# A mixer's slots reordered, output projections moved closer, the last norm by halves, softmax division on POOL

## The chip, the cores and the metric

The kernel runs on the 8 cores of one Trainium2 chip. Every core does the same program on its own request (one prompt of 2048 tokens and 16 sampled tokens). The metric is device time of the slowest core in microseconds (us), the median of several runs.

## The reference

One layer of a decoder, d_model 1024, d_ff 2816:

```
h = LN1(alpha*h + 0.5 * swiglu(h, ffn1))
h = LN2(alpha*h + (sig(ga)*(A @ w_attn_out) + sig(gb)*(R @ w_ret_out)) @ w_o)
h = LN3(alpha*h + 0.5 * swiglu(h, ffn2))
```

A is sliding-window attention (window 128, 8 heads of 64 with 2 KV heads, a relative bias and a sink for each head), computed for a block of 128 queries against the block itself and the one before: p = exp(s - m) / (sum exp(s - m) + exp(sink - m)), o = p v. R is retention: 4 heads of 128, rotary q and k, in chunks of 128 tokens: out = (q k^T * decay) v + q S, and the state S = gamma^128 S + k^T v; then a norm for each head and a swish gate gr. All of q, k, v, gr, ga and gb are projections of h. The sampled tokens go the same way, with cached keys and values and an old state.

## The kernel before

The tokens are 17 tiles (16 of 128 prompt tokens and one of 16 sampled tokens) in five groups of 512, 512, 512, 256 and 272. Activations are kept transposed in bf16 (hT). The five engines run hand-written instruction lists (pe_prog, act_prog, dve_prog, pool_prog, sp_prog) and meet by semaphores; each engine and each DMA queue takes its list in order, so the order of the calls in these functions is the order of the work.

The stages are FFN1 (110 "units" of 16 matmuls each, lines 780 to 804, then the down projection with a norm for each tile), the mixer, the gates with the output projections, and FFN2 like FFN1. A unit computes two 128-column blocks for one group and takes one of four pairs of PSUM banks. At the very start SP loads seven small constants, while POOL loads the first weights and xT; after unit 2 TensorE makes two small matmuls for the bias (lines 1080 to 1083).

**The mixer** is a loop of 16 slots, one for each prompt tile s (line 1094 for TensorE, 1266 for ACT, 1590 for DVE, 663 for POOL, 527 for SP). In slot s TensorE does the scores of tile s into PSUM banks 0 to 3; the transposed q and ka projections of later tiles (pe_ct, banks 4 and 5, as CT_SLOT lists them; none after slot 11); PV of s-2; then from hT the projections vr (bank 2), q and k (banks 0 and 1), gr (bank 3) and v (bank 4), and between them U (k^T v, bank 6) and rs and ro of the retention of s-1 (bank 7). From slot 8 on it also applies two old states of sampled tokens a slot (pe_state, line 982). The scores use banks 0 to 3 again, so those of the next slot wait until the rotary, vr and sgr have read them (lines 868 to 870), and the projections wait until DVE has taken the scores out (d_E, line 922).

ACT copies the scores (E), does the exponentials head by head, tanh of gr (act_tg), and moves vr, v, the state (Sb) and outputs out of PSUM. DVE merges the two halves of the scores (L1404), adds the bias (L1408), takes the maximum (L1411, L1413), divides (dve_P, L1483), masks the transposed P twice (L1449, L1450), does the rotary products (L1442, L1443), the retention mask (scm), the state (S), the gate (sgr, L1488) and the statistics of the head norm (stats, gn, gn2). POOL adds the rotary halves (L681, L682), takes roots (L698), and makes Sg (L693) and r (L706). SP transposes qk, r and P by DMA (lines 503 to 518) and loads tables and old states.

**Gates and projections** follow one list, order_gates (line 760), which all engines walk: 40 gates (24 matmuls of 512, 256 or 272 columns each); after the gates of WO_AT an output projection with norm for a tile (16 matmuls, PSUM banks 4 and 5), then the remaining ones after every third of the first 16 FFN2 units. Unit 16 needs all tiles normed, transposed and back in hT (line 788). Its norm is split: statistics at once, the rest after the next gate or unit.

**The last norm** (dve_ln, line 1365) waits for both halves of a tile's down projection, adds the residual, takes statistics, gets the root from POOL (L600) and is stored by SP (line 479).

## Time and profile before

| What | us |
|---|---|
| three runs, median (lowest, highest) | 1524.64 (1524.18, 1524.67) |
| the profiled execution, its own time | 1526.24 |
| its span on core 0, the slowest (others 1511.6 to 1518.4) | 1524.7 |
| TensorE busy (share of the span) | 1410.4 (93%) |
| DVE busy | 702.4 (46%) |
| ACT busy | 347.9 (23%) |
| POOL busy | 288.3 (19%) |
| the chain that ended last: TensorE / DVE / issue / DMA | 85% / 9% / 2% / 2% |

The span runs from the first to the last instruction on the slowest core; what lies around it is 1.5 us. L12 is line 12 of the kernel. Engines are PE (TensorE matmul), PEld (its weight loads), DVE, ACT, POOL and SP. A matmul's end is modelled, so the difference between two starts says more than a length. A bracket after an instruction gives the idle time of its engine just before it and what ended it.

### The profile page before, as it was taken

What the parts mean: (1) busy time and instruction counts of PE and PEld (TensorE: products, weight loads), DVE (VectorE), ACT (ScalarE), POOL (GpSimd) and SP (SyncE); (2) the same over time, 40 slices, a digit from 0 to 9 for tenths busy, and PEclk for the clock granted to TensorE, in tenths of its full rate; (3) what the DMA queues carried; (4) which work ended last, traced back from release to release, by engine and by line L of the source; (5) the groups of instructions that cost most, each with busy time, mean ns of one, the idle gap of its engine ahead of it and who ended that gap; (6) DMA issues with size and microseconds to landing.
All of it is one profiled execution on the core that took longest, in us unless ns stands there. A gap on an engine that the chain in (4) does not pass through costs nothing.

```text
span 1524.7 us, 21933 instructions; the slowest of 8 cores (1511.6 to 1524.7 us)
## 1 busy us (share of the span) xinstructions
PE 1410.4 (93%) x7759; PEld 738.6 (48%) x7759; DVE 702.4 (46%) x1165; ACT 347.9 (23%) x859; POOL 288.3 (19%) x312
## 2 busy tenths in 40 slices
PE   5999999999999877787789999999899999999996
PEld 2555555554444433344344444654555555544442
DVE  0222212225455687888674466665222222235554
ACT  1111111111111554555442222222111111100000
POOL 2010001001121142333234222220111111011111
PEclk9999999999999998999789999999999999999998
DMA  9393235114998244333229723372645546132221
GB/s 153 64 164 63 49 63 83 56 30 116 183 170 184 48 61 62 61 71 69 64 53 163 162 82 98 105 178 65 117 89 110 117 111 139 53 116 99 111 110 56
DMA packets 122763, 150.54 MB, mean 99 GB/s; under 512 B 81912, under 2 KB 85760, under 8 KB 122368
## 3 DMA queue, kind: packets, MB, share of 16 engines
q1 hardware_dynamic: 105632, 95.09, 24.1%
q0 software_dynamic: 17024, 54.05, 21.7%
q8 instruction: 64, 1.05, 0.3%
q14 instruction: 43, 0.35, 0.1%
HBM read 154.20 MB, written 32.09 MB: 122 GB/s over the span
## 4 chain that ended last, share of the span: by engine, by line
PE 85%; DVE 9%; issue 2%; DMA 2%; ACT 1%; POOL 0%; DVEq 0%; POOLq 0%; ACTq 0%; SPq 0%
PE ps L802 40%; PE ps L821 21%; PE ps L1043 4%; PE ps L934 4%; PE ps L927 3%; PE ps L1007 3%; PE ps L1012 3%; PE ps L1023 2%; PE ps L1028 1%; DVE E L1404 1%; PE ps L991 1%; DMA hT<-xT 1%; DVE PTm L1450 1%; PE ps L941 1%; DVE PTm L1449 1%
## 5 line engine op out<-in xcount | busy, mean ns | idle before, releaser
L802 PE MATMUL ps<-hT,wup 128*128 128x512 bf16 (+2 forms) x3520 | 620.1, 339 | 24.9 <-DMA hT<-xT 17.8
L802 PEld LDWEIGHTS ps<-hT,wup 128*128 128x128 bf16 x3520 | 345.4, 98 | 298.6 <-issue 29.0
L1362 DVE TENSOR_TENSOR actT<-sg,ps 128x512 bf16<-128x512 f32 (+2 forms) x220 | 128.5, 584 | 457.4 <-ACT sg L1153 457.0
L821 PE MATMUL ps<-wdn,actT 128*128 128x512 bf16 (+1 forms) x1496 | 323.8, 379 | 3.8 <-DVE actT L1362 2.5
L821 PEld LDWEIGHTS ps<-wdn,actT 128*128 128x128 bf16 (+1 forms) x1496 | 145.1, 97 | 182.4 <-issue 6.9
L1153 ACT ACTIVATE sg<-ps 128x512 f32<-128x512 f32 (+2 forms) x220 | 113.3, 515 | 507.3 <-PE ps L802 505.9
L600 POOL TENSOR_TENSOR mvt<-mvt,cst 128x1 f32<-128x1 f32 x51 | 59.0, 1157 | 478.2 <-DVE mvt L1380 478.2
L1373 DVE SCALAR_TENSOR_TENSOR xr<-ps,xr 128x1024 f32<-128x1024 f32 (+1 forms) x34 | 41.6, 1224 | 129.5 <-PE ps L821 129.5
L927 PE MATMUL ps<-w1b,hT 128*128 128x512 bf16 x128 | 44.9, 514 | 33.7 <-DVE E L1404 33.7
L718 POOL TENSOR_TENSOR mT<-ma,tb 128x512 bf16<-128x512 f32 (+2 forms) x40 | 51.3, 1284 | 101.2 <-DVE tb L1500 83.9
L934 PE MATMUL ps<-w1b,hT 128*128 128x512 bf16 x256 | 65.0, 412 | 0.0
L1007 PE MATMUL ps<-hT,gw 128*128 128x512 bf16 (+2 forms) x320 | 62.4, 338 | 0.9 <-ACT vtok L1224 0.9
L1012 PE MATMUL ps<-hT,gw 128*128 128x512 bf16 (+2 forms) x320 | 62.4, 338 | 0.6 <-ACT tb L1239 0.6
L1043 PE MATMUL ps<-wo,mT 128*128 128x512 bf16 (+1 forms) x272 | 61.5, 379 | 0.0
L587 POOL DMA_DIRECT2D wup<-f1u x22 | 12.0, 556 | 220.5 <-PE ps L802 219.7
L1391 DVE SCALAR_TENSOR_TENSOR xr<-xr,mvt,lnb 128x1024 f32<-128x1024 f32 (+1 forms) x34 | 43.7, 1284 | 18.3 <-POOL mvt L600 18.3
L645 POOL TENSOR_TENSOR stS<-stS,cst 128x512 f32<-128x512 f32 x16 | 16.6, 1038 | 181.4 <-DMA stS<-st 165.6
L1161 ACT CAST hb<-xr 128x1024 bf16<-128x1024 f32 (+1 forms) x17 | 17.8, 1045 | 142.9 <-DVE xr L1391 107.8
L1188 ACT ACTIVATE E<-E,sm 128x128 f32<-128x128 f32 x128 | 49.6, 395 | 3.1 <-DVE sm L1416 3.0
L1496 DVE SCALAR_TENSOR_TENSOR ma<-ta,ps 128x512 f32<-128x512 f32 (+2 forms) x40 | 23.3, 582 | 52.9 <-PE ps L1023 33.2
L681 POOL TENSOR_TENSOR qk<-rA,rB 128x512 bf16<-128x512 f32 x16 | 20.3, 1270 | 141.0 <-DVE rB L1443 141.0
L1376 DVE BATCH_NORM_STATS2 stt<-xr 128x6 f32<-128x512 f32 (+1 forms) x68 | 43.7, 684 | 3.5
(170 smaller groups left out, 1268.0 us busy)
## 6 DMA issues: line engine op xcount, KB each, us to landing
wup<-f1u POOLq DMA_DIRECT2D x22, 512.0 KB, 7.5
wup<-f2u POOLq DMA_DIRECT2D x22, 512.0 KB, 5.6
xr<-xp SPq DMA_DIRECT2D x16, 512.0 KB, 4.2
res<-xr SPq DMA_DIRECT2D x16, 512.0 KB, 6.6
xm<-res SPq DMA_DIRECT2D x16, 512.0 KB, 3.4
res<-xm SPq DMA_DIRECT2D x16, 512.0 KB, 2.7
xr<-res SPq DMA_DIRECT2D x16, 512.0 KB, 3.4
yp<-xr SPq DMA_DIRECT2D x16, 512.0 KB, 2.6
```

Of the source, the lines that this page charges most:

```text
L600: e.tensor_tensor(out=mvt[:, 3:4], in0=mvt[:, 2:3], in1=cst[:, C_MH:C_MH + 1], op=ALU.pow).then_inc(sem("g_rstd"), 1)
L718: e.tensor_tensor(out=mT[g][:, dt, 0:n], in0=ma[v % 2][:, 0:n], in1=tb[v % 2][:, 0:n], op=ALU.add).then_inc(sem("g_m"), 1)
L802: ins = e.matmul(ps[:, b + half, 0:n], lhsT=wup[(j + 2) % 6][:, kc, half, :], rhs=hT[g][:, kc, :], start=(kc == 0), stop=(kc == 7))
L821: ins = e.matmul(ps[0:n, 2 * (i % 3) + dh, :], lhsT=actT[g][:, j, lc:lc + n], rhs=wdn[:, j, dh * 512:(dh + 1) * 512], start=(j == 0), stop ...
L927: ins = e.matmul(ps[:, 2, :], lhsT=hT[g][:, kc, lc:lc + 128], rhs=w1b[:, kc, 1152:1664], start=(kc == 0), stop=(kc == 7))
L934: ins = e.matmul(ps[:, b, :], lhsT=hT[g][:, kc, lc:lc + 128], rhs=w1b[:, kc, 128 + b * 512:640 + b * 512], start=(kc == 0), stop=(kc == 7))
L1007: ins = e.matmul(ps[:, 0, 0:n], lhsT=gw[dt][:, kc, :], rhs=hT[g][:, kc, :], start=(kc == 0), stop=(kc == 7))
L1012: ins = e.matmul(ps[:, 1, 0:n], lhsT=gw[dt][:, 8 + kc, :], rhs=hT[g][:, kc, :], start=(kc == 0), stop=(kc == 7))
L1043: ins = e.matmul(ps[0:n, 4 + dh, :], lhsT=mT[g][:, kc, lc:lc + n], rhs=wo[:, kc, dh * 512:(dh + 1) * 512], start=(kc == 0), stop=(kc == 7))
L1153: e.activation(out=sg[u % 3][:, 0:n], in_=ps[:, 2 * pair_of(f, u), 0:n], func=AF.Silu).then_inc(sem("a_silu"), 1)
L1188: e.activation(out=E[s % 2][:, h, :], in_=E[s % 2][:, h, :], func=AF.Exp, bias=sm[:, s % 2, 1, h:h + 1], accum_out=sm[:, s % 2, 2, h:h + 1])
L1362: e.tensor_tensor(out=actT[g][:, j, :], in0=sg[u % 3][:, 0:n], in1=ps[:, 2 * pair_of(f, u) + 1, 0:n], op=ALU.mult).then_inc(sem("d_act"), 1)
```

## The change

It reorders the calls of the mixer on each engine; moves the division of the softmax from DVE to POOL (pool_P) and the transposition of P from a DMA to TensorE (pe_PT, into PSUM bank 5, which the masks then read); takes the negated maximum in the reduction; puts 14 instead of 13 output projections among the gates; splits the norm and the store of the last tile in halves; lets SP's constant loads wait for the first activations, and moves the two bias matmuls behind unit 6. Cut to its core:

```diff
-WO_AT = [11, 13, 15, 17, 19, 21, 23, 26, 29, 31, 34, 37, 39]
+WO_AT = [11, 13, 15, 17, 19, 21, 23, 25, 27, 29, 31, 33, 36, 39]
...
         def sp_prog(e):
+            e.wait_ge(sem("ld_xT0"), 32)
             e.dma_start(out=cst[:], in_=consts_d).then_inc(sem("ld_set"), 16)
...
+                if stage == 2 and i == NT - 1:
+                    for dh in range(2):
+                        e.wait_ge(sem("d_last"), dh + 1)
+                        e.dma_start(out=yp[c0:c0 + n, dh * 512:dh * 512 + 512], in_=xr(stage, i)[:, dh * 512:dh * 512 + 512]
+                                    ).then_inc(sem("st_last"), 16)
+                    continue
...
-                if s >= 1:
-                    sp_PT(e, s - 1)
...
                 if s >= 2:
                     pool_gn(e, s - 2)
-                    pool_Sg(e, s - 2)
+                if s >= 1:
+                    pool_P(e, s - 1)
                 if s >= 2:
                     pool_r(e, s - 2)
...
                 e.tensor_tensor(out=qk[s % 2][:, :, 64:128], in0=rA[:, :, 1, :], in1=rB[:, :, 0, :], op=ALU.add).then_inc(sem("g_rot"), 1)
+                if s >= 1:
+                    pool_Sg(e, s - 1)
...
             pool_gn(e, 14)
-            pool_Sg(e, 14)
+            pool_P(e, 15)
...
+        def pool_P(e, s):
+            e.wait_ge(sem("d_rec"), s + 1)
+            if s:
+                e.wait_ge(sem("p_PT"), s)
+            e.tensor_tensor(out=Pb[:], in0=E[s % 2][:], in1=sm[:, s % 2, 0, :].unsqueeze(2).to_broadcast([128, 8, 128]), op=ALU.mult
+                            ).then_inc(sem("d_P"), 1)
...
+                    if f == 1 and i == NT - 1 and dh == 0:
+                        ins.then_inc(sem("p_last"), 1)
...
+        def pe_PT(e, k):
+            e.wait_ge(sem("d_P"), k + 1)
+            e.wait_ge(sem("a_ct"), ct_until(min(k + 1, 15)))
+            if k == SMP_SLOT + 1:
+                e.wait_ge(sem("a_sqT"), 1)
+            if k == 0:
+                e.wait_ge(sem("t_hT"), 16 * NT)
+            for i in range(8):
+                ins = e.transpose(out=psT16[5][:, i * 128:(i + 1) * 128], in_=Pb[:, i, :], identity=identb[:])
+            ins.then_inc(sem("p_PT"), 1)
...
-            for u in range(3):
+            for u in range(7):
                 pe_unit(e, 0, u)
 
             e.wait_ge(sem("ld_set"), 16 * 7)
+            e.wait_ge(sem("d_act"), 4)
...
             for s in range(16):
                 pe_scores(e, s)
+                if s >= 2:
+                    pe_ro(e, s - 2)
+                if s == SMP_SLOT + 2:
+                    pe_sampled_qkT(e)
                 for _ in CT_SLOT[s]:
                     pe_ct(e, nct)
                     nct += 1
                 if s >= 2:
                     pe_PV(e, s - 2)
+                pe_proj_qk(e, s)
+                if s >= 1:
+                    pe_rs(e, s - 1)
                 pe_proj_vr(e, s)
+                if s >= ST_SLOT:
+                    pe_state(e, 2 * (s - ST_SLOT))
+                pe_proj_gr(e, s)
                 if s >= 1:
                     pe_U(e, s - 1)
-                    pe_rs(e, s - 1)
-                if s >= ST_SLOT:
-                    pe_state(e, 2 * (s - ST_SLOT))
-                pe_proj_qk(e, s)
+                    pe_PT(e, s - 1)
                 if s >= ST_SLOT:
                     pe_state(e, 2 * (s - ST_SLOT) + 1)
-                pe_proj_gr(e, s)
-                if s >= 1:
-                    pe_ro(e, s - 1)
                 pe_proj_v(e, s)
...
+            pe_ro(e, 14)
...
             for h in range(8):
-                if h == 7:
+                if h == 4:
+                    act_vr(e, s)
+                    if s >= 2:
+                        act_Sb(e, s - 1)
                     act_tg(e, s)
...
-                act_vr(e, s)
                 act_exp(e, s)
                 act_v(e, s)
-                if s >= 1:
-                    act_Sb(e, s)
...
+        def dve_last(e, own):
...
+            for dh in range(2):
+                c = slice(dh * 512, dh * 512 + 512)
+                if dh == 0:
+                    e.wait_ge(sem("p_last"), 1)
+                else:
+                    e.wait_ge(sem("p_dn"), 2 * NT)
+                own.done(e.scalar_tensor_tensor(out=h[:, c], in0=ps[:, 2 * (i % 3) + dh, :], scalar=CS, in1=h[:, c], op0=ALU.mult, op1=ALU.add))
+                own.wait()
+                own.done(e.bn_stats(out=stt[:, dh, :], in_=h[:, c]))
...
+            for dh in range(2):
+                c = slice(dh * 512, dh * 512 + 512)
+                e.scalar_tensor_tensor(out=h[:, c], in0=h[:, c], scalar=mvt[:, 3:4], in1=lnw[1][:, c], op0=ALU.mult, op1=ALU.add
+                                       ).then_inc(sem("d_last"), 1)
...
-            own.done(e.tensor_reduce(out=q[:, 0, :], in_=x[:], axis=AX.X, op=ALU.max))
-            own.wait()
-            own.done(e.tensor_tensor(out=q[:, 0, :], in0=q[:, 0, :], in1=sinkb[:], op=ALU.max))
-            own.wait()
-            e.tensor_tensor(out=q[:, 4, :], in0=sinkb[:], in1=q[:, 0, :], op=ALU.subtract)
-            e.tensor_scalar(out=q[:, 1, :], in0=q[:, 0, :], scalar1=-1.0, scalar2=None, op0=ALU.mult).then_inc(sem("d_max"), 1)
+
+            own.done(e.tensor_reduce(out=q[:, 0, :], in_=x[:], axis=AX.X, op=ALU.max, negate=True))
+            own.wait()
+            own.done(e.tensor_tensor(out=q[:, 1, :], in0=q[:, 0, :], in1=nsink[:], op=ALU.min))
+            own.wait()
+            e.tensor_tensor(out=q[:, 4, :], in0=sinkb[:], in1=q[:, 1, :], op=ALU.add).then_inc(sem("d_max"), 1)
...
-            e.wait_ge(sem("t_PT"), 16 * (k + 1))
+            e.wait_ge(sem("p_PT"), k + 1)
...
+            pt = psT16[5].rearrange("p (h q) -> p h q", q=128)
+            e.tensor_tensor(out=PTm[:, 0, :, :], in0=pt, in1=trib[:, 0, :].unsqueeze(1).to_broadcast([128, 8, 128]), op=ALU.mult)
...
             for s in range(16):
                 if s >= 2:
-                    dve_gn(e, s - 2, own)
+                    dve_stats(e, s - 2, own)
                 if s >= 1:
                     dve_rec(e, s - 1, own)
+                if s >= 2:
+                    dve_gn(e, s - 2, own)
                 dve_E(e, s, own)
+                dve_rot(e, s)
                 if s >= 1:
-                    dve_P(e, s - 1)
                     dve_scm(e, s - 1)
-                dve_rot(e, s)
+                    dve_S(e, s - 1)
                 dve_sgr(e, s)
                 if s >= 1:
-                    dve_S(e, s - 1)
                     dve_PT(e, s - 1)
-                    dve_stats(e, s - 1, own)
```

Beside this the waits are set for the new order (the projections' wait for d_E goes with q and k; ro, scm and Sb wait for the retention matmuls of the slot before), ACT does the first seven units ahead of the bias copies, DVE four units ahead of its setup, and the tail after slot 15 puts rs ahead of U and adds the last transposition after gate 1.

## Rows read from the trace of the kernel before

**Rows 1.** Busy time by stretch: us, busy us of each engine (instructions), granted clock, DMA share, GB/s
```profile
900.60:1013.30 112.70, 107.25 (x690) 65.68 (x689) 71.02 (x114) 28.06 (x58) 34.40 (x36) 1.00 0.49 120
1072.05:1085.92 13.87, 7.48 (x66) 6.06 (x65) 6.84 (x11) 2.47 (x5) 1.68 (x3) 0.92 0.43 72
```

**Rows 2.** The same view: slots 2-7, 8-11, 12-15, then slots 9 and 12 alone
```profile
538.27:647.93 109.66, 83.11 (x482) 41.04 (x482) 88.07 (x159) 57.09 (x190) 38.09 (x32) 0.89 0.38 62
647.93:717.68 69.75, 55.72 (x392) 33.54 (x392) 55.60 (x106) 37.57 (x128) 23.18 (x21) 0.95 0.34 76
717.68:793.50 75.82, 57.75 (x332) 32.59 (x333) 52.05 (x93) 33.23 (x121) 22.50 (x20) 0.77 0.26 55
666.10:682.82 16.72, 13.71 (x104) 8.30 (x100) 13.89 (x27) 10.25 (x34) 5.79 (x6) 1.00 0.35 79
717.68:739.18 21.50, 15.86 (x84) 8.81 (x84) 13.95 (x27) 8.91 (x32) 6.15 (x6) 0.75 0.26 61
```

**Rows 3.** Instructions in order, DVE, one slot: start us, us, line, operation [idle before]
```profile
642.33 0.69 DVE L1488 SCALAR_TENSOR_TENSOR sgr<-sgr,ps 128x512 f32<-128x512 f32 x1
...
643.53 0.83 DVE L1449 TENSOR_TENSOR PTm<-PT,trib 128x1024 bf16<-128x1024 bf16 x1
...
645.97 0.88 DVE L1455 BATCH_NORM_STATS2 gst<-ps 128x6 f32<-128x128 f32 x4
...
647.93 1.27 DVE L1404 COPY_PREDICATED E<-pmask,ps 128x1024 f32<-128x1024 int32 x1
649.10 0.70 DVE L1470 SCALAR_TENSOR_TENSOR gmv<-gmv 128x4 f32<-128x4 f32 x1
...
652.36 0.65 DVE L1413 TENSOR_TENSOR sm<-sm,sinkb 128x8 f32<-128x8 f32 x1
...
657.95 1.23 DVE L1442 TENSOR_TENSOR rA<-ps,rot 128x1024 f32<-128x1024 f32 x1 [2.79 <-PE ps L934]
```

**Rows 4.** Instructions in order, POOL, the same slot
```profile
647.75 1.02 POOL L698 TENSOR_TENSOR gmv<-gmv,cst 128x4 f32<-128x4 f32 x1 [2.25 <-DVE gmv L1464]
648.74 1.04 POOL L693 TENSOR_TENSOR Sg<-Sst,cst 128x512 f32<-128x512 f32 x1
651.72 1.27 POOL L706 TENSOR_TENSOR rr<-on,sgr 128x512 bf16<-128x512 f32 x1 [1.94 <-ACT on L1202]
```

**Rows 5.** Instructions in order, ACT, the same slot
```profile
643.70 0.62 ACT L1195 CAST Sb<-Sst 128x512 bf16<-128x512 f32 x1 [0.84 <-DVE Sst L1432]
...
652.51 1.14 ACT L1215 ACTIVATE vrb<-ps,cst 128x128 bf16<-128x128 f32 x4 [1.05 <-PE ps L927]
...
653.92 0.40 ACT L1188 ACTIVATE E<-E,sm 128x128 f32<-128x128 f32 x1
```

**Rows 6.** Instructions in order, TensorE, the same slot, and one transposition of a later stage
```profile
641.76 0.61 PE L950 MATMUL ps<-w1b,hT 128*128 128x128 bf16 x8
...
649.46 2.95 PE L927 MATMUL ps<-w1b,hT 128*128 128x512 bf16 x8 [1.99 <-DVE E L1404]
...
654.16 3.61 PE L934 MATMUL ps<-w1b,hT 128*128 128x512 bf16 x16
657.61 0.95 PE L991 MATMUL ps<-qkT,stR 128*128 128x1 f32 x8
...
837.32 0.22 PE L1054 MATMUL ps<-identb,rrs 128*128 128x128 bf16 x1
```

**Rows 7.** The transpositions of q and k by DMA (line 508), from issue to landing
```profile
DMA to landing us min/median/max: 3.0/3.1/10.1
```

**Rows 8.** The start: TensorE's first matmuls; SP's DMA queue in the first 20 us
```profile
17.85 12.59 PE L802 MATMUL ps<-hT,wup 128*128 128x512 bf16 x48 [17.85 <-DMA hT<-xT]
...
q1 hardware_dynamic: 805, 0.49, 13.3%
```

**Rows 9.** Instructions in order, DVE, the last norm
```profile
1510.55 1.23 DVE L1373 SCALAR_TENSOR_TENSOR xr<-ps,xr 128x1024 f32<-128x1024 f32 x1 [3.67 <-PE ps L821]
1511.87 1.29 DVE L1376 BATCH_NORM_STATS2 stt<-xr 128x6 f32<-128x512 f32 x2
```

More of the change, by code:

```diff
@@ L409, in sp_prog @@
             for i in range(4):
-                e.wait_ge(sem("st_h%d" % i), 16 * x_total(3, i))
+                e.wait_ge(sem("st_h%d" % i), 16 * (x_total(3, i) - (1 if i == (NT - 1) % ring(2) else 0)))
+            e.wait_ge(sem("st_last"), 32)
             for name in ("st_kws", "st_vws", "st_kn", "st_vn", "st_kwp", "st_vwp", "st_sp"):
@@ L769, in order_gates @@
                     done += 1
-            for u in range(3 * (NT - done) + 4):
+            for u in range(NINT):
                 o.append(("up", u))
@@ L1083, in pe_prog @@
             e.wait_ge(sem("set_done"), 1)
-            for u in range(3, NU):
+            for u in range(7, NU):
                 pe_unit(e, 0, u)
@@ L1241, in act_prog @@
         def act_prog(e):
-            for u in range(3):
+            for u in range(7):
                 act_unit(e, 0, u)
@@ L1248, in act_prog @@
             e.copy(out=biasx[:], in_=ps[:, 7, 0:128]).then_inc(sem("set_done"), 1)
-            for u in range(3, NU):
+            for u in range(7, NU):
                 act_unit(e, 0, u)
@@ L1267, in act_prog @@
                 act_E(e, s)
+                if s == SMP_SLOT + 2:
+                    e.wait_ge(sem("p_sqT"), 1)
+                    e.copy(out=qkT32[:].rearrange("p a b -> p (a b)"), in_=ps[:, 5, 0:256]).then_inc(sem("a_sqT"), 1)
                 for _ in CT_SLOT[s]:
@@ L1421, in dve_scm @@
                 e.wait_ge(sem("ld_mg"), 16)
+            else:
+                e.wait_ge(sem("p_ro"), k)
             e.tensor_tensor(out=scm[:].rearrange("p a b -> p (a b)"), in0=ps[:, 7, :], in1=mg[:].rearrange("p a b -> p (a b)"), op=ALU.mult
@@ L1580, in dve_prog @@
             own = Own(e)
+            for u in range(4):
+                dve_unit(e, 0, u)
             e.wait_ge(sem("ld_set"), 16 * 7)
+            e.tensor_scalar(out=nsink[:], in0=sinkb[:], scalar1=-1.0, scalar2=None, op0=ALU.mult)
             e.tensor_copy(out=identb[:], in_=ident).then_inc(sem("d_set"), 1)
@@ L1586, in dve_prog @@
             e.tensor_tensor(out=pmask[:], in0=cset[:, S_TRI:S_TRI + 128], in1=ident, op=ALU.subtract).then_inc(sem("d_set"), 1)
-            for u in range(NU):
+            for u in range(4, NU):
                 dve_unit(e, 0, u)
```

71 lines of the change are left out of this document (35 added, 36 removed).

## The prediction, made before the changed kernel was run

> **What bounds the kernel now.** I read the busy shares first, then the chain of waits, then busy time by stage, then one slot of the mixer instruction by instruction. TensorE is busy nearly always, so a gain has to come out of its gaps. Most of them lie in the 16 slots of the mixer: the three stretches that hold slots 2 to 7, 8 to 11 and 12 to 15 last 109.66, 69.75 and 75.82 us, and TensorE is busy 83.11, 55.72 and 57.75 us of them, at a granted clock of 0.89, 0.95 and 0.77 [rows 2]. A slot with old states took 16.72 us where the clock stayed at 1.00, and 21.50 where it was 0.75 [rows 2]. The other gaps are small: 5.45 us (112.70 less 107.25) in the gates and output projections, 6.39 us (13.87 less 7.48) after the last output projection [rows 1], the wait for the first activations [rows 8], and the tail of the last norm [rows 9].
>
> Inside a slot the reader should see a ring: DVE ends sgr, TensorE makes scores, ACT copies them, DVE masks them (L1404), and only then may TensorE project (1.99 us idle before L927 [rows 6]). DVE is busy for most of a slot, but waits 2.79 us at the rotary for the q,k projection [rows 3], which stands behind vr, U, rs and an old state. The reorder aims at that wait.
>
> Two pairs of rows show a cost that matters later. L1470, four elements wide, takes 0.70 us and ends at 649.80, when POOL's L693 ends (648.74 + 1.04); L1413, eight wide, takes 0.65 us and ends at 653.01, with POOL's L706 (651.72 + 1.27) [rows 3, 4]. So a DVE operation with both inputs in SBUF stands still while POOL works.
>
> **The mixer, part by part.** I count a slot of the changed kernel in us from the start of sgr.
> - S now comes ahead of sgr; the two took 1.20 with their gaps (642.33 to 643.53), so half of it, 0.60, from sgr to PT.
> - The two masks of P now read PSUM. Not shown before; bounds 0.83 each (L1449, from SBUF) and 1.23 (L1442, the same size from PSUM) [rows 3]. I take 1.22, nearest to the row with the same source: stats at 3.04. With only one operand from SBUF they no longer stand behind POOL.
> - stats, rec, gn take the same 1.96 as from L1455 to L1404 [rows 3], in another order: L1404 at 5.00, ends 6.27.
> - POOL's gn starts 0.18 before L1404 and its next work 0.99 later [rows 3, 4]: 5.81. That is now P, twice the elements of L693 or L706: bounds 2.08 and 2.54, I take 2.3 between them, so it ends at 8.11. gn2 meets it and ends with it.
> - The maximum comes 2.56 after gn2's end, as before (649.80 to 652.36), and again stands behind r, which starts 1.92 after gn2's end and lasts 1.27 [rows 3, 4]: 11.34. The negation inside the reduction saves one small operation, about 0.1. Rotary can start at 11.55. P of 1.2 no longer lies between, but gn2 stands still for 1.6 longer: for DVE the move of P alone gives nothing.
> - ACT: four of eight exponentials at 0.40, vr 1.14, Sb 0.62 [rows 5] after 11.75, to 15.1. S waits for that Sb, which now stands behind vr: 15.2, so the next sgr **15.8**.
> - TensorE: q,k starts 0.26 after L1404's end (649.20 to 649.46) at 6.53 and takes 3.45 (654.16 to the next at 657.61) [rows 3, 6], to 9.98. vr and gr have half its columns each, 1.73, rs and U together some 0.4; with 0.2 to DVE, S can start at 14.1 and sgr at 14.7, plus e, the loss to the lower clock, plus 0.95 where an old state stands ahead of gr [rows 6].
>
> So a slot lasts the greater of 15.8 and 14.7 + e (15.65 + e with states). For e I take what slots lost before. Slots 2 to 7: 0.11 of 18.3 us is 2.0 at most; L927 alone shows 2.95 against 1.73, so 1.2 at least; I take 1.75, since U, rs and part of q,k ran slow too. Slots 8 to 11: 69.75/4 less 16.72, 0.7, falling on every other slot. Slots 12 to 15: 75.82/4 less 16.72, 2.2 [rows 2].
>
> Slots 2 to 7: six of 16.45 are 98.7. The transposition of q,k lands after 3.1, but at worst after 10.1 [rows 7]; POOL issues two gate-weight loads among these slots, and as rs now comes earlier I add 1 for each: 100.7, **-9.0**. Slots 8 to 11: two of 15.8, two of 17.0: 65.6, **-4.2**. Slots 12 to 15: 17.85 each: 71.4, **-4.4**. Slots 0 and 1: -1, between 0 and -2, for a tanh that no longer stands behind seven exponentials. The end of slot 15: +1.2, four exponentials ahead of vtok, for which the first gate waits (bounds 0 and 2). Mixer: **-17.4**.
>
> What else is moved: SP loses 16 transpositions of P, so those of r and the loads of old states behind them issue earlier. q,k's transposition now waits for ro of two slots back, made right after scores, and its 3.1 end well before rs. TensorE gets eight transpositions a slot. Eight 128-column matmuls (L950) took 0.61, and a transposition (L1054) 0.22, as one of those does [rows 6]. They lie between U and scores, while DVE does S and sgr: nothing on the path; without that cover 0.6 a slot. The six gate loads on POOL come behind the last P now; the gates ahead of their first use cover it.
>
> **The rest.** Output projections: the last one has 7 units of FFN2 behind it rather than 4. Its norm, transposition and return took 13.87 against 7.48 of work [rows 1]. Three more 512-column units (16 matmuls, like L934's 3.45 [rows 6]) are 10.35 more cover, so the 6.39 of idle time go. In the gates 5.45 were idle [rows 1]: closer spacing takes some waits away and may add others: -1, bounds -3 and +2. Together **-7.4**.
>
> Last norm: residual (1.23) and statistics (1.29) lie on the path after the last matmul [rows 9]; half of each goes beside TensorE, 1.26, and the last store is half as long, 0.1: **-1.4**. Writing by halves adds one issue on SP, beside DVE's second half.
>
> Start: the constants' share of the DMA engines is 13.3% of the first 20 us, 2.7 us, most of it ahead of the activations that TensorE awaits until 17.85 [rows 8]. I take **-2.3**, as some of it fell later (bounds 0 and -2.7). They land later now, but are needed only after unit 6.
>
> Sum: -17.4 - 7.4 - 1.4 - 2.3 = -28.5. The profiled execution took 1526.24, 1.6 above the median of 1524.64: 1497.7 by its time, **1496** by the median.
>
> **Rivals.**
> 1. The clock holds (e = 0): less idle time in a slot keeps it at 1.00, as in the slot of 16.72 [rows 2]. Then 15.8 everywhere: 96.8, 63.2, 63.2, that is -12.9 - 6.6 - 12.6 + 0.2 = -31.9, with the rest -43: **1482**. For it: that slot. Against: 2 us and more of idle time before the projections stay. Were gn2 and the sum behind it to start ahead of P as well, 14.7 and 15.65 would be left: 1474. The Trainium skill, "SBUF — State Buffer", in its summary rules for kernel authors, says that of the two the second to issue fully blocks; the rows agree where POOL was first, 0.70 and 0.65 us, and none shows the other order.
> 2. The slower one: the lower clock now falls on the q,k projection, ahead of everything else in the slot. The price is e; the sum turns at an e of 3.6 on the average of 14 slots (28.5/14 above 1.6) and can be told from no change at 3.8. If every slot lost 5, as that of 21.50 did over 16.72 [rows 2]: slots of 19.7 and 20.65, +10.5 + 12.9 + 6.8 + 0.2, with the rest +19: **1544**. For it: clock 0.77 in slots 12 to 15. Against: most slots lost under 2.
> 3. The transpositions don't overlap: eight at the full 0.22 [rows 6] are 1.8 instead of 0.6, and scores, behind them and v, come 0.6 later in slots 2 to 7 and 1.5 later in the eight with states: +16, **1512**. For it: each waits for a new weight load. Against: L950's eight, with loads too, overlap. The Trainium skill, "TensorE: Matmul & The Clock Gate", Part 4, puts a transposition at some 275 ns inside a kernel, by which eight would take an estimated 2.2 us; the row's 0.22 us is shorter.
> 4. Gains are given back elsewhere (gate loads, closer projections): half of the mixer's, -9, -5 for the projections, -1.4, nothing at the start: **1509**.
> 5. What the change takes away was hidden anyway: **1524**.
>
> **Numbers.** Forecast (1488 to 1504) 0.45; rival 1 0.2; rival 2 0.07; rival 3 0.07; rival 4 0.17; rival 5 0.04. A measurement of this kernel can tell about 0.2% (3 us) from no change. Faster: 0.45 + 0.2 + 0.17 + 0.06 of rival 3 = 0.88; same, 0.04 + 0.01, 0.05; slower 0.07. The range leaves out rivals 2 and 5, the slow edge of 3 and 4, and the lowest of rival 1: 1479 to 1516.
>
> **What would show it.** Right: slots near 16.4 us; gn2 lasting 2 us and ending with P on POOL; the rotary waiting little for q,k; S released by Sb or U; no wait before unit 16 of FFN2; the first matmul before 16 us; under 13.5 us from the last matmul to the end. Wrong: transpositions over 1 us a slot, scores waiting for v, a clock below 0.75 in slots 2 to 11, new waits of the gates for DVE.

## The result, and the profile after

The changed kernel takes 1469.53 us (median of four runs) against 1524.66: a ratio of 0.9637, 95% interval 0.9615 to 0.9659. It is 55 us faster where 28.5 were forecast, and lies below the predicted range and below the lowest time that a rival gave (1474). In some executions of any of these kernels two or more cores show a lower granted clock than the rest; the ratios leave out those that it made much longer, and where a profile fell into one (the runs e9, e10, e12 and e13, and cores 0 and 1 of b1) its other cores are read.

The profiled execution took 1470.2 us with a span of 1468.6 on core 3. Put beside that of before, its 56.0 us lie here:

| Stretch | before | after | measured | forecast |
|---|---|---|---|---|
| start to the end of FFN1 | 495.26 | 495.34 | 0 | -2.3 |
| slot 0 to the first gate | 284.1 | 239.6 | -44.6 | -17.4 |
| first gate to the start of FFN2's down projection | 554.7 | 544.7 | -10.0 | -7.4 |
| down projection to the end | 176.5 | 174.9 | -1.6 | -1.4 |

Between the first two rows lie 14.1 us in both kernels. Almost all of the miss is the mixer's. Busy time by stretch (us, busy us of PE, PEld, DVE, ACT, POOL with instructions, granted clock, DMA share, GB/s) of the changed kernel: slots 2 to 7, 8 to 11, 12 to 15, then one slot without and one with old states, then FFN2's units 12 and on.

```profile
535.58:628.68 93.10, 77.81 (x526) 39.44 (x524) 80.54 (x148) 56.03 (x189) 46.54 (x37) 0.97 0.33 56
628.68:687.26 58.58, 55.38 (x437) 34.61 (x436) 52.66 (x97) 38.30 (x130) 30.62 (x24) 1.00 0.33 71
687.26:749.00 61.74, 51.30 (x364) 29.82 (x365) 51.78 (x89) 34.01 (x122) 30.72 (x24) 0.92 0.28 54
599.74:614.21 14.47, 12.05 (x87) 6.28 (x88) 13.23 (x26) 9.15 (x32) 7.65 (x6) 1.00 0.17 36
687.26:703.39 16.13, 13.36 (x92) 7.53 (x92) 13.22 (x25) 8.92 (x32) 7.69 (x6) 0.89 0.36 65
974.67:1016.21 41.54, 41.54 (x193) 18.44 (x192) 22.15 (x30) 9.80 (x13) 1.65 (x3) 1.00 0.26 73
```

Against [rows 2] the reader should see two things at once: the slots are shorter, and the clock is 0.97, 1.00 and 0.92 where it was 0.89, 0.95 and 0.77. The last row answers [rows 1]: TensorE has no idle time where the wait ahead of unit 16 was.

The slot of 14.47 us, instruction by instruction. DVE first (start us, us, line, operation, in brackets the idle time before and what ended it):

```profile
599.74 1.30 DVE L1465 COPY_PREDICATED E<-pmask,ps 128x1024 f32<-128x1024 int32 x1
601.07 1.78 DVE L1534 SCALAR_TENSOR_TENSOR gmv<-gmv 128x4 f32<-128x4 f32 x1
602.78 1.21 DVE L1469 TENSOR_TENSOR E<-E,Bcomb 128x1024 f32<-128x1024 f32 x1
...
605.41 0.65 DVE L1475 TENSOR_TENSOR sm<-sm,nsink 128x8 f32<-128x8 f32 x1
606.16 0.17 DVE L1477 TENSOR_TENSOR sm<-sinkb,sm 128x8 f32<-128x8 f32 x1
606.41 1.23 DVE L1505 TENSOR_TENSOR rA<-ps,rot 128x1024 f32<-128x1024 f32 x1
...
609.75 0.69 DVE L1495 TENSOR_TENSOR Sst<-Sg,ps 128x512 f32<-128x512 f32 x1 [0.39 <-ACT Sb L1228]
610.36 0.68 DVE L1545 SCALAR_TENSOR_TENSOR sgr<-sgr,ps 128x512 f32<-128x512 f32 x1
610.95 0.68 DVE L1513 TENSOR_TENSOR PTm<-ps,trib 128x1024 bf16<-128x1024 bf16 x1
611.55 0.68 DVE L1514 TENSOR_TENSOR PTm<-ps,trib 128x1024 bf16<-128x1024 bf16 x1
612.45 0.89 DVE L1519 BATCH_NORM_STATS2 gst<-ps 128x6 f32<-128x128 f32 x4 [0.22 <-PE ps L916]
```

POOL in the same slot:

```profile
600.94 1.90 POOL L702 TENSOR_TENSOR Pb<-E,sm 128x1024 bf16<-128x1024 f32 x1
604.77 1.27 POOL L715 TENSOR_TENSOR rr<-on,sgr 128x512 bf16<-128x512 f32 x1 [1.94 <-ACT on L1235]
```

And TensorE:

```profile
601.29 3.61 PE L956 MATMUL ps<-w1b,hT 128*128 128x512 bf16 x16 [0.93 <-DVE E L1465]
...
608.64 0.61 PE L927 MATMUL ps<-identb,Pb 128*128 128x128 bf16 x8
609.09 0.61 PE L972 MATMUL ps<-w1b,hT 128*128 128x128 bf16 x8
611.18 0.61 PE L886 MATMUL ps<-kaT,qaT 64*128 64x256 bf16 x8 [1.48 <-DVE sgr L1545]
```

Much of the forecast's slot is there. gn2 (L1534) lasts 1.78 and ends with P on POOL (600.94 + 1.90 = 602.84); the rotary (L1505) no longer waits, where it lost 2.79 [rows 3]; S (L1495) is released by Sb; the eight transpositions (L927) take 0.61 beside other work. What is not there is the 1.22 for each mask of P: the second starts 0.60 after the first (610.95 to 611.55). From one sgr to the next the ring is 14.47, and the forecast said 15.8.

The start and the last norm, which answer [rows 8] and [rows 9]:

```profile
16.13 15.66 PE L811 MATMUL ps<-hT,wup 128*128 128x512 bf16 x64 [16.13 <-DMA hT<-xT]
33.74 10.52 PE L811 MATMUL ps<-hT,wup 128*128 128x512 bf16 x48 [1.95 <-DMA hT<-xT]
...
45.96 2.32 PE L811 MATMUL ps<-hT,wup 128*128 128x512 bf16 x10 [0.77 <-DVE actT L1393]
```

```profile
1455.61 0.69 DVE L1436 SCALAR_TENSOR_TENSOR xr<-ps,xr 128x512 f32<-128x512 f32 x1 [1.86 <-PE ps L830]
1456.40 0.69 DVE L1438 BATCH_NORM_STATS2 stt<-xr 128x6 f32<-128x512 f32 x1
```

TensorE starts 1.72 us earlier and then waits 1.95 for the next activations and 0.77 for DVE. The last residual and statistics are halved, 1.38 instead of 2.52.

### The profile page after: what moved, and what is told of

It is laid out like the page before. It is cut to its first block, busy times and chain, and to the rows that moved or that the text cites. A ratio compares the mean times of both kernels' runs of the same rounds, so it can differ in the third digit from the quotient of the medians.

```text
span 1468.6 us, 22199 instructions; the slowest of 8 cores (1459.4 to 1468.6 us)
## 1 busy us (share of the span) xinstructions
PE 1396.2 (95%) x7887; PEld 735.7 (50%) x7887; DVE 684.5 (47%) x1136; ACT 347.1 (24%) x859; POOL 313.7 (21%) x328
## 3 DMA queue, kind: packets, MB, share of 16 engines
q8 instruction: 65, 1.06, 0.3%
## 4 chain that ended last, share of the span: by engine, by line
PE 87%; DVE 5%; DMA 3%; issue 2%; ACT 1%; POOL 0%; SPq 0%; DVEq 0%; POOLq 0%; ACTq 0%
PE ps L811 40%; PE ps L830 22%; PE ps L1066 4%; PE ps L1030 3%; PE ps L1035 3%; PE ps L956 3%; PE ps L1046 2%; PE ps L1051 2%; DMA Jm<-cset 2%; PE ps L864 1%; PE ps L963 1%; PE ps L945 1%; DVE E L1465 1%; DMA hT<-xT 1%; PE ps L1014 1%
## 5 line engine op out<-in xcount | busy, mean ns | idle before, releaser
L956 PE MATMUL ps<-w1b,hT 128*128 128x512 bf16 x256 | 62.8, 402 | 17.5 <-DVE E L1465 17.4
L1066 PE MATMUL ps<-wo,mT 128*128 128x512 bf16 (+1 forms) x272 | 63.2, 386 | 0.1
L956 PEld LDWEIGHTS ps<-w1b,hT 128*128 128x128 bf16 x256 | 25.1, 102 | 54.5 <-issue 30.7
L1422 DVE SCALAR_TENSOR_TENSOR xr<-xr,mvt,lnb 128x1024 f32<-128x1024 f32 (+1 forms) x33 | 42.4, 1284 | 16.7 <-POOL mvt L599 16.5
L1030 PEld LDWEIGHTS ps<-hT,gw 128*128 128x128 bf16 x320 | 31.1, 98 | 25.5 <-issue 1.1
```

Source lines behind the costliest of these rows:

```text
L956: ins = e.matmul(ps[:, b, :], lhsT=hT[g][:, kc, lc:lc + 128], rhs=w1b[:, kc, 128 + b * 512:640 + b * 512], start=(kc == 0), stop=(kc == 7))
L1030: ins = e.matmul(ps[:, 0, 0:n], lhsT=gw[dt][:, kc, :], rhs=hT[g][:, kc, :], start=(kc == 0), stop=(kc == 7))
L1066: ins = e.matmul(ps[0:n, 4 + dh, :], lhsT=mT[g][:, kc, lc:lc + n], rhs=wo[:, kc, dh * 512:(dh + 1) * 512], start=(kc == 0), stop=(kc == 7))
```

## The experiments

Each is judged by its ratio to the kernel before, with the 95% interval, and by the time from slot 0's first L1465 (or its twin) to the first gate, read in the profiled execution: on the slowest core (e9, e10 and e13: core 0; e12: core 3; b1: core 7), and as the median of the cores. An interval is mostly 3 to 7 us wide on either side, so differences under that count only where the profile shows them. The cores of one execution differ too, in the mixer by 7 us after and by 10 before, so parts are compared by their medians.

| Run | Edit | Ratio to before | Mixer, us | Median of cores |
|---|---|---|---|---|
| before | | 1 | 284.1 | 277.1 |
| after | | 0.9637 [0.9615, 0.9659] | 239.6 | 235.6 |
| e1 | masks with 32-bit operand | 0.975 [0.9718, 0.9781] | 253.6 | 248.0 |
| e8 | P transposed by DMA | 0.9804 [0.9767, 0.9842] | 249.2 | 247.9 |
| e9 | TensorE's order undone | 0.9899 [0.9812, 0.9987] | 267.3 | 268.5 |
| e13 | ACT's order undone | 0.9843 [0.9818, 0.9868] | 271.4 | 270.8 |
| b1 | before, TensorE's order alone | 0.9941 [0.9909, 0.9973] | 273.2 | 269.6 |
| b2 | before, both orders | 0.9789 [0.9764, 0.9814] | 251.9 | 248.8 |
| e5 | before, extra matmuls | 0.993 [0.9904, 0.9956] | 272.1 | 271.5 |
| e6 | after, extra matmuls | 0.964 [0.9599, 0.968] | 233.9 | 230.5 |
| e3 | P on DVE | 0.9653 [0.9632, 0.9673] | 239.0 | 238.9 |
| e4 | P behind r on POOL | 0.964 [0.961, 0.9669] | 237.4 | 236.1 |
| e2 | old spacing of the projections | 0.9691 [0.9647, 0.9735] | 236.4 | 234.6 |
| e7 | old start | one comparable run, 1469.63 us | 239.0 | 235.7 |
| e10 | gate loads later | 0.9595 [0.9562, 0.9628] | 233.5 | 234.0 |
| e11 | e3, e6 and e10 together | 0.9595 [0.9561, 0.9629] | 226.7 | 225.7 |
| e12 | e11, FFN2's loads one by one | 0.9605 [0.9588, 0.9622] | 225.7 | 225.7 |

### e1: the masks at single rate

```diff
-            e.tensor_tensor(out=PTm[:, 0, :, :], in0=pt, in1=trib[:, 0, :].unsqueeze(1).to_broadcast([128, 8, 128]), op=ALU.mult)
+            e.tensor_tensor(out=PTm[:, 0, :, :], in0=pt, in1=trib32[:, 0, :].unsqueeze(1).to_broadcast([128, 8, 128]), op=ALU.mult)
```

> The two masks of P get a 32-bit mask in place of the 16-bit one; nothing else is changed. Theory (masks mis-sized): the 0.60 us each took instead of the 1.22 forecast is the double rate of 16-bit inputs, also from PSUM; with a 32-bit mask each takes about 1.22, the slot grows by 1.24, and 14 to 16 slots give +17 to +20 us, more (up to +30) if the granted clock of the mixer falls from 0.96 with the longer slot. Rival (the masks lie beside other work, and the gain came from the clock alone): masks of 1.2, and the time within 3 us of the changed kernel.

Instructions in order on DVE in a slot of e1, then its busy time by stretch for slots 2 to 7 and 8 to 11:

```profile
614.23 1.22 DVE L1514 TENSOR_TENSOR PTm<-ps,trib 128x1024 bf16<-128x1024 bf16 x1
615.36 1.22 DVE L1515 TENSOR_TENSOR PTm<-ps,trib 128x1024 bf16<-128x1024 bf16 x1
```

```profile
537.25:633.46 96.21, 78.46 (x515) 39.20 (x514) 85.83 (x147) 55.75 (x187) 46.54 (x37) 0.94 0.28 54
633.46:696.97 63.51, 57.28 (x446) 35.92 (x443) 57.49 (x98) 38.78 (x131) 30.66 (x24) 0.98 0.28 66
```

Both masks have this edit. The operand's type alone nearly doubles them (0.60 to 1.13 from start to start), and the mixer grows by 14.0 us (12.4 by the medians), slots 12 to 15 from 61.74 to 66.8 (696.97 to the first gate at 763.77) with them. The theory said +17 to +20: by the ratio it is (0.975 less 0.9637) of 1524.66, 17.2, and by the median times (1484.31) 14.8, a little under it. More follows from the two stretches: with the masks at nearly the price that the forecast gave them, they take 96.21 and 63.51 us, and rival 1 (the clock holds) had worked out 96.8 and 63.2. That they are so near is partly luck. Most of these slots take 15.2 to 15.6 us, less than rival 1's 15.8, and slots 4 (18.9) and 8 (17.2, at a clock of 0.94) make up for it. What it does show is that the loss to the lower clock in slots 2 to 11 stayed small even with the long masks.

### e9, b1, e13, b2: two orders that need each other

```diff
 e9 (after); b1 is in the main the reverse, in before
+                pe_proj_vr(e, s)
+                if s >= 1:
+                    pe_U(e, s - 1)
+                    pe_rs(e, s - 1)
...
                 pe_proj_qk(e, s)
-                if s >= 1:
-                    pe_rs(e, s - 1)
-                pe_proj_vr(e, s)
```

> The slot's projections go back to the order of the kernel before (vr, U, rs, state, then q,k, state, gr, transpositions of P, v), all else as in the changed kernel. Theory (the reorder carries a gain of its own): q,k end 2.1 to 3.1 us later, the rotary's first multiply, which waits for nothing now, waits 0.7 us in slots without states and 1.6 with them, and sgr moves by as much: +5 for slots 2 to 7, +12 for slots 8 to 15, so +15 to +20 us; with a lower granted clock again (below 0.92 for the mixer) up to +35. Rival (the gain came from the masks on TensorE and the divisions on POOL, not from the order): within 4 us of the changed kernel.

The mixer's median grows by 32.9 us, more than expected. The ratio's interval is wide because one of its three times is 1522.55; the other two, 1500.6 and 1501.25, are some 31 above the changed kernel. DVE in a slot of 16.25 us:

```profile
615.41 1.23 DVE L1505 TENSOR_TENSOR rA<-ps,rot 128x1024 f32<-128x1024 f32 x1 [2.33 <-PE ps L956]
```

The rotary waits 2.33 for q,k instead of the 0.7 that was expected, because rs, ahead of q and k in this order, itself waits 1.26 for ACT's on. The clock stayed at 0.98 in slots 2 to 11 of this core.

> The kernel before with the order of TensorE's projections alone changed (q,k, rs, vr, state, gr, U, state, ro, v); masks, division and transposition of P as before. Theory (the order takes the rotary's 2.8 us wait away by itself, and undoing it in the changed kernel cost about 30): 15 to 32 us faster than the kernel before. Rival (the parts need each other: with P's masks standing behind POOL, with S behind sgr and Sb behind all exponentials, DVE's ring sets the slot): less than 8 us faster.

The result is far nearer to the rival: 0.9941 is 9 us (4 to 14 by the interval), and the mixer's median falls by 7.5. On core 6 six of the slots 5 to 11 take 16.0 to 16.4, where before had 16.7 to 18.7 on its slowest core and 16.0 to 18.2 on core 6; on core 1, at a lower clock, most take 17.12. The rotary's wait is gone on both, and the slot is little shorter. ACT of a slot on core 1 shows why (instructions in order):

```profile
656.92 1.14 ACT L1216 ACTIVATE vrb<-ps,cst 128x128 bf16<-128x128 f32 x4 [4.82 <-PE ps L923]
657.94 0.42 ACT L1189 ACTIVATE E<-E,sm 128x128 f32<-128x128 f32 x1
...
660.63 0.59 ACT L1211 ACTIVATE sgr<-ps 128x512 f32<-128x512 f32 x1
```

DVE of the same kernel, the rotary's end and the next work:

```profile
656.85 1.22 DVE L1444 TENSOR_TENSOR rB<-ps,rot 128x1024 f32<-128x1024 f32 x1
661.32 0.69 DVE L1489 SCALAR_TENSOR_TENSOR sgr<-sgr,ps 128x512 f32<-128x512 f32 x1 [3.26 <-ACT sgr L1211]
```

ACT stands 4.82 us at vr, which now comes later, with eight exponentials queued behind it whose inputs are ready; the tanh for sgr stands behind seven of them, and DVE waits 3.26 for it (1.96 on core 6). The wait went from one engine's queue into another's. What it needs was then tried from both sides:

```diff
 b2 (b1, ACT's order as in the change but for Sb); e13 is the reverse, in after
-                if h == 7:
+                if h == 4:
+                    act_vr(e, s)
                     act_tg(e, s)
...
-                act_vr(e, s)
                 act_exp(e, s)
```

> The kernel before with TensorE's projections in the new order and, on ACT, vr and the tanh of gr behind four of the eight exponentials instead of ahead of all and behind seven; nothing else. Theory (the order needs ACT's order, as ACT takes its work strictly in turn): sgr waits no longer for the tanh (3.3 us a slot with the order alone), slots of 17.1 become 14.5 to 15.5, and the time falls by 18 to 32 us against the order alone. Rival (without masks that read PSUM and S ahead of sgr, DVE's ring stays): slots stay above 16.5, less than 8 us gained over the order alone.

> The changed kernel with ACT's order undone: vr ahead of all exponentials, the tanh of gr behind seven; Sb stays behind four. Theory (TensorE's order and ACT's only pay together): the exponentials wait some 1 to 2 us for vr, the tanh comes 1.5 to 3 us later, sgr waits for it, slots of 14.5 become 16 to 17.5, and the time grows by 20 to 40 us, about as much as undoing the order of TensorE. Rival: within 8 us of the changed kernel.

By the medians of the mixer b2 takes 20.8 less than b1 and 28.3 less than before: the theory, though its slots are longer than expected, on core 1 15.1 to 16.5 from slot 2 to 14, with one of 19.8, and DVE still waits 1.29 us for the tanh in one of 15.28. e13 takes 35.2 more than after: the theory again. DVE in a slot of 16.81 us of e13:

```profile
606.86 0.69 DVE L1545 SCALAR_TENSOR_TENSOR sgr<-sgr,ps 128x512 f32<-128x512 f32 x1 [0.96 <-ACT sgr L1242]
```

Here S waits 0.84 for Sb, sgr 0.96 for the tanh and stats 1.06 for ro, 2.25 more than the same three in after, and 16.81 is 2.34 more than 14.47. Either order undone costs 33 to 35 us of the mixer, TensorE's alone gains 7.5 and both 28.3. They are one edit in two queues.

### e8: P transposed by DMA

```diff
-            pt = psT16[5].rearrange("p (h q) -> p h q", q=128)
-            e.tensor_tensor(out=PTm[:, 0, :, :], in0=pt, in1=trib[:, 0, :].unsqueeze(1).to_broadcast([128, 8, 128]), op=ALU.mult)
+            e.tensor_tensor(out=PTm[:, 0, :, :], in0=PT[:], in1=trib[:, 0, :].unsqueeze(1).to_broadcast([128, 8, 128]), op=ALU.mult)
```

> P is transposed by a DMA again, and the two masks read its SBUF copy; TensorE's eight transpositions go. Theory (the transpositions on TensorE cost next to nothing, their gain is that the masks read PSUM): the masks go from 0.60 us each to 0.7 or 0.8 where POOL works on q and k, TensorE saves 0.6 a slot that nothing waits for, and the time is 0 to 6 us longer. Rival A (TensorE sets the slots, so the 0.6 counts): 5 to 10 us shorter. Rival B (the transfer lands late or delays that of q,k): the masks or rs wait, and it is over 8 us longer.

Over 8 us longer, as rival B has it, but in the slots for another reason than it gives: DVE waits there for no transfer. Instructions in order, DVE, of two slots:

```profile
626.57 1.12 DVE L1509 TENSOR_TENSOR PTm<-PT,trib 128x1024 bf16<-128x1024 bf16 x1
627.61 1.52 DVE L1510 TENSOR_TENSOR PTm<-PT,trib 128x1024 bf16<-128x1024 bf16 x1
...
645.14 0.68 DVE L1510 TENSOR_TENSOR PTm<-PT,trib 128x1024 bf16<-128x1024 bf16 x1
```

The same mask takes 0.68 alone and up to 1.52 while POOL adds up q and k and makes Sg, now that both its inputs lie in SBUF. Slots of 14.47 become 15.45, and the mixer's median grows by 12.3. Another 18 us are one wait after the mixer, of PV for the masks of tile 15. The transposition for them is issued beside six gate loads (762.83 to 765.54), and lands after 33.5 us where the median is 3.1:

```profile
PE ps L935 <- DVE PTm L1510: 19.0, 2, 18.2
```

(a row of the waits of TensorE: total us, times, longest us). That one belongs to where this experiment issues the transfer, and says nothing of the slots. Beside b2 the slots tell how the mixer's gain is made up: of 41.5 us by the medians the two orders alone gave 28.3, and the masks from PSUM cost 12.3 when undone, together nearly all of it. That the two simply add up was not tested.

### e5, e6: matmuls put into the gap

```diff
+                if s >= 12:
+                    g, lc = place(s)
+                    for kc in range(8):
+                        e.matmul(ps[:, 5, :], lhsT=hT[g][:, kc, lc:lc + 128], rhs=w1b[:, kc, 1152:1664], start=(kc == 0), stop=(kc == 7))
```

> The kernel before, with 8 extra matmuls of 512 columns (their output is used by nothing) in slots 12 to 15, put where TensorE waits for the masked scores ahead of the projections. They are 1.73 us at full clock, in a gap of about 2 us. Theory (idle time of TensorE inside a slot is what lowers the clock, and the clock is what slots 12 to 15 lost): in spite of the added work these four slots go from 75.8 us to between 67 and 71, their granted clock from 0.77 to over 0.9, and the time falls by 4 to 9 us against the kernel before. Rival (the clock falls for another reason, in the time around these slots): the extra matmuls run at the lower clock, 3.5 us each group in a gap of 2, and the time grows by 3 to 8 us.

> The changed kernel with the same 8 extra matmuls (unused output) in slots 12 to 15, ahead of the projection of q and k. Theory (idle time ahead of the projection is what lowered the clock in slots 12 and 13): 16.1 and 16.3 us become 14.6 to 14.8 as in slots 9 to 11, clock of slots 12 to 15 from 0.92 to 0.98 or more, 2.5 to 4 us less time. Rival: slots unchanged or longer by up to 1.7 us each, time 0 to +6.

Busy time by stretch, e5, slot 12 alone and slots 12 to 15:

```profile
715.26:734.25 18.99, 16.23 (x97) 8.43 (x96) 13.96 (x28) 9.13 (x33) 6.17 (x6) 0.86 0.32 70
715.26:782.63 67.37, 58.13 (x365) 31.54 (x364) 52.08 (x93) 33.81 (x122) 22.51 (x20) 0.89 0.28 62
```

The same view of e6, slots 12 to 15:

```profile
686.97:743.92 56.95, 52.77 (x393) 31.00 (x392) 51.80 (x88) 33.34 (x122) 30.63 (x24) 1.00 0.29 58
```

More work in less time: with 32 matmuls added the kernel before is faster by 0.7%, its slots 12 to 15 take 67.37 against 75.82 (72.5 to 72.7 on the other seven cores of before), and their clock goes from 0.77 to 0.89. In the changed kernel the same edit brings the clock from 0.92 to 1.00, these four slots from 61.74 to 56.95, and slots 12 and 13 from 16.13 and 16.27 to 14.76 and 14.60. What filled the gap was of no use to anything, so in these slots it was the empty gap ahead of the projections that cost the clock. e6 is no faster in all: the profiled core waits 9.6 us in a gate for ACT, which waits 15.1 for a transposition, on which more under e11.

### e3, e4: where the division is made

```diff
 e3
-                if s >= 1:
-                    pool_P(e, s - 1)
...
+                if s >= 1:
+                    dve_P(e, s - 1)
 e4: pool_P behind pool_r
```

> The division (P) goes back to DVE, ahead of the rotary; all else as in the changed kernel. Theory (forecast of the prediction: moving P to POOL gave DVE nothing, since gn2 stands still behind it): gn2 falls from 1.78 to about 0.65 us, P takes about 1.2 on DVE, so DVE's ring gains 0.1 or loses 0.1 by that and the time stays within 4 us; faster by up to 10 us if gn2, the negated maximum and r move forward together. Rival (the move of P is worth its 1.2 us): slots longer by 1.0 to 1.2, +14 to +18 us.

> POOL makes r ahead of P, all else as in the changed kernel. Theory (gn2 stands behind P on POOL, and this is on the ring): gn2 falls from 1.78 to 0.7 or less, the slot loses 0.9 to 1.0 where DVE's ring sets it, and the time falls by 8 to 13 us. Rival (the stall moves: P then meets the reduction, the exponentials' bias or the rotary of the same slot): another DVE operation takes 1 us longer and the time stays within 3 us. Second rival: the slot is set by TensorE, and nothing changes (within 3 us) with gn2 short.

DVE in a slot of e3, then in one of e4:

```profile
605.81 0.17 DVE L1524 SCALAR_TENSOR_TENSOR gmv<-gmv 128x4 f32<-128x4 f32 x1
...
609.46 1.23 DVE L1537 TENSOR_TENSOR Pb<-E,sm 128x1024 bf16<-128x1024 f32 x1
```

```profile
600.07 0.17 DVE L1534 SCALAR_TENSOR_TENSOR gmv<-gmv 128x4 f32<-128x4 f32 x1
...
603.55 1.75 DVE L1477 TENSOR_TENSOR sm<-sinkb,sm 128x8 f32<-128x8 f32 x1
```

With P on DVE, gn2 falls to 0.17 and slots 5 to 7 take 13.76 each, 0.71 less than with P on POOL; in slots 8 to 11 the two are nearly equal (58.33 and 58.58). So the move of P costs DVE's ring a little and gives it nothing. The time is the same because slot 4 of e3 took 23.5 us instead of 19.5, with TensorE waiting 6.4 for a transposition of q and k. In e4 gn2 is as short, and the eight-element L1477 now stands still for P, 1.75 instead of 0.17: the first rival, with slots of 14.44 us. The stall belongs to POOL's 1.90 us, not to the operation that meets it.

### e2, e7: the other terms

```diff
 e2
-WO_AT = [11, 13, 15, 17, 19, 21, 23, 25, 27, 29, 31, 33, 36, 39]
+WO_AT = [11, 13, 15, 17, 19, 21, 23, 26, 29, 31, 34, 37, 39]
 e7
-            e.wait_ge(sem("ld_xT0"), 32)
-            for u in range(7):
+            for u in range(3):
```

> The output projections get their old spacing (13 places at wider spacing, 4 units of the second FFN behind the last one instead of 7); all else as in the changed kernel. Theory (the forecast's -7.4 for this part): the wait ahead of the 16th unit of the second FFN comes back with about 6.4 us, and the gates' and output projections' time grows by 7 to 10 in all. Rival (the mixer's earlier end, or the changed slots, removed that wait): within 3 us.

> The start as before (the constants ahead of the activations, 3 units of the first FFN ahead of the setup); all else as in the changed kernel. Theory (the 1.7 us that the first matmul comes earlier are given back while TensorE waits for the second activations, so the forecast's -2.3 is nil): within 1.5 us of the changed kernel. Rival (it is worth 2 us or more): 2 to 3 us slower.

e2 takes 1479.99 us (median), 10.5 more than after, with these waits of TensorE from the first gate to FFN2's down projection, among others:

```profile
PE ps L811 <- DMA hT<-hb: 6.0, 1, 6.0
PE ps L1046 <- DVE ma L1553: 2.1, 5, 0.7
```

The first is the wait ahead of unit 16, and the second is waits inside the gates. So the spacing carries all of the 10.0. e7's one comparable time, 1469.63, is that of after, and its FFN1 ends at 495.41 where that of after ended at 495.34: the start is worth nothing.

### e10, e11, e12: what is left

```diff
 e10
-                if s in (2, 4):
-                    pool_gw(e, s // 2 - 1)
                 if s >= 2:
                     pool_gn(e, s - 2)
...
                     pool_r(e, s - 2)
+                if s in (2, 4):
+                    pool_gw(e, s // 2 - 1)
 e12
-                    if i == GEND[3] + 2:
-                        for j in range(4):
-                            pool_wup(e, 1, j)
+                    if GEND[3] + 2 <= i < GEND[3] + 6:
+                        pool_wup(e, 1, i - GEND[3] - 2)
```

> The two gate-weight loads that POOL issues at the start of slots 2 and 4 are issued behind its r of the same slot instead, some 6 us later; all else as in the changed kernel. Theory (the load issued at the start of slot 4 shares the DMA engines with the transposition of q and k, which then lands after 10.6 us instead of 3): slot 4 goes from 19.5 us to 14.5 to 15, rs waits for no transfer in slots 2 to 5, and the time falls by 3 to 8 us. Rival (the load meets another transfer, that of r or the next q,k): one of the next slots grows by as much, and the time stays within 2 us.

> The changed kernel with three edits together: the division on DVE again, the two gate-weight loads behind r, and the 8 extra matmuls (unused output) in slots 12 to 15. Theory (slots 2 to 7 are set by DVE's stall behind the division on POOL, slot 4 by the gate load, slots 12 to 15 by the clock): slots 2 to 7 take 13.8 to 14.6 each, slots 8 to 15 14.6, and the time falls by 8 to 14 us against the changed kernel. Rival (what is gained in the mixer is waited for in the gates, at their weights or at a norm): the mixer is as short, and the time falls by less than 4.

> The kernel with division on DVE, late gate loads and extra matmuls (unused output) in slots 12 to 15, and besides the four loads of the second FFN's first weights issued one behind each of four gates instead of all at once. Theory (all four at once hold up a transposition of the norm's output for some 20 us on some cores, ACT waits 15 us for it and TensorE 6 to 10 for ACT): no core waits over 3 us there, all cores end within 1452 to 1457, and the time is 10 to 15 us below the changed kernel. Rival (another transfer is met, or the first up unit waits for its weights): within 4 us of the kernel without this edit.

e10's comparable times are 1464.75 to 1465.18, against 1468.46 to 1470.2 for after (the intervals of the two ratios overlap a little); slot 4 is 14.8 on every core read, where it was 15.0 to 19.7 in after, and slots 5 to 11 did not grow. e11's mixer is 12.9 us shorter than after's on the slowest core, and its comparable times are 1463.78 to 1466.7: some cores end at 1452, others at 1461 to 1465, and the slowest counts. A wait of TensorE on the core of e11 that ended last (6.5 us on core 7), then one on core 5 of e12, with ACT of the same core:

```profile
PE ps L1020 <- ACT ta L1262: 9.8, 1, 9.8
```

```profile
PE ps L800 <- DVE tb L1557: 11.5, 1, 11.5
...
967.88 1.04 ACT L1182 CAST hb<-xm 128x1024 bf16<-128x1024 f32 x1 [15.82 <-DMA hT<-hb]
```

In e11 four loads of FFN2's weights are issued at 935.00, 0.28 us behind a transposition of the norm's output; ACT then waits 15.27 for that transposition, and the gates stand behind ACT. With the loads one by one (e12) the same thing happens a tile later, which is the rival's other transfer. On core 5 the next transposition is issued at 943.10, 0.30 us ahead of the third load, and lands after 24.7 us; ACT waits 15.82 for it, its last work for the gates stands behind, and TensorE waits for that at the first unit of FFN2. It does not wait there for late weights: those of this unit had landed at 942.85, and it starts at 970.58. e10 is the shortest edit whose times lie below those of the changed kernel; the extra matmuls add nothing that reaches the slowest core.

## Why the prediction missed

**The ring, right but for the masks.** Replayed with 0.60 for each mask, the forecast's stats come 1.24 sooner, and 15.8 becomes 14.56; 14.47 was measured. Its three parts miss by little and partly cancel: from sgr to stats 2.09 against 1.80, as stats waits 0.22 for ro, from stats to L1465 1.76 against 1.96, from there to sgr 10.62 against 10.80. (P lasted 1.90 where 2.3 was taken, but began 0.4 later, so that its end came 3.10 after the start of L1465, and 3.11 was forecast: two misses that cancel by luck.) The chain behind it, gn2 behind P, the maximum behind r, four exponentials, vr, Sb, S, is as forecast. The step that failed is the choice between the bounds: 1.22 was taken because L1442 has the same source, PSUM, but that row is of 32-bit data and the masks are 16-bit. Two masks at 1.22 are 2.44 us, just what the two took before (643.53 to 645.97 [rows 3]), so the forecast gave this part of the change no gain at all. Nor was 0.83 a lower bound: L1449 had both inputs in SBUF beside POOL, and the same operation alone took 0.68 (e8). e1 shows the type to be the cause. The Trainium skill, "VectorE: DVE Perf Modes", in "Why PSUM operands drop a tier", says that an operand in PSUM caps an operation at the double rate of packed 16-bit data, and at the single rate for fp32. The two measured prices, 0.60 and 1.13 from start to start, agree.

**The loss to the clock, too large.** e was taken from what slots of before had lost: 1.75, 0.7 and 2.2 us. In slots 2 to 11 it was nearly nothing: the clock was 1.00 in slots 8 to 11 and in the slot of 14.47 us. That was rival 1, given 0.2. The argument against it was that 2 us of idle time ahead of the projections stay. In slots 2 to 11 at most 1.21 us stayed, 0.93 in the slot above, of 1.99 before [rows 6]. In slots 12 to 15 the argument held, 2.54 to 2.58 us stayed, and the clock cost 4.8 us there (61.74 less e6's 56.95) where 8.2 were taken (four slots of 17.85 instead of 15.8). TensorE in slots 13 and 14:

```profile
704.93 4.44 PE L956 MATMUL ps<-w1b,hT 128*128 128x512 bf16 x12 [2.54 <-DVE E L1465]
...
721.24 3.61 PE L956 MATMUL ps<-w1b,hT 128*128 128x512 bf16 x16 [2.58 <-DVE E L1465]
```

The first slot ran at a clock of 0.90 and took 16.27 us, the second at 1.00 and took 14.60. So e5 and e6 show that filling this gap brings the clock back, but a gap of this length does not always cost it, and what decides was not shown. The forecast took e as a property of the slots, while it hangs on a gap that the masks help to set (1.87 us in slots 5 and 7 of e1, 1.12 in those of after).

**How the 27.2 us of the mixer divide.** Slots 2 to 15 were forecast at 100.7 + 65.6 + 71.4 = 237.7 and took 213.4. e1 takes 96.2 + 63.5 + 66.8 = 226.5 with the masks at nearly the forecast's price. So 13.1 of the 24.3 are the masks with what they do to the clock, and 11.2 are the balance of the other terms: too much for the clock and a slot summed at 15.8 where e1's took 15.2, less too little for the gate loads. The rest, 3, is slots 0 and 1 (-2.8 where -1 was forecast) and the +1.2 at the end, which did not come: the first gate waits 0.49 us for vtok, the copy of v.

**Gate loads, too small.** 2 us were forecast for slots 2 to 7; slot 4 alone lost 5 (19.49 against 14.47) on the slowest core, 0.5 to 5.2 on the eight, and e10 removes it.

**P on POOL: right.** "For DVE the move of P alone gives nothing" was measured at 0.71 us a slot lost in slots 5 to 7 (e3). The Trainium skill, "SBUF — State Buffer", in its summary rules for kernel authors, says that when a DVE operation has two inputs in SBUF and the POOL one reads SBUF, the second to issue blocks until the first has finished. e4 agrees: P runs there from 603.38 to 605.28, and the L1477 that starts at 603.55 ends at 605.30.

**The transpositions** overlap as forecast (0.61), so rival 3 fell. **The rest:** -10.0 for projections and gates where -7.4 was taken, the 6.39 as forecast and the gates' own term -3.6 rather than -1, just past its bound of -3 (e2); -1.6 for the norm where -1.4 was; and nothing for the start where -2.3 was, as the wait only moved to the next activations (e7).

**What was not seen at all** is that TensorE's order is worth little by itself. The forecast costed them together, so no number fell by it, but whoever reads it would take the rotary's wait for the gain. b1 shows that it is not.
